# Top-k selection of an attention kernel: threshold search by bits instead of rounds of eight

**Trace summary.** How to read it: one execution, slowest core, us unless ns; L and a number is a source line. 1 busy time by engine, 2 the same in 40 slices (tenths; PEclk the granted TensorE clock), 3 DMA queues, 4 the chain that set the end, 5 groups by cost and what they waited for, 6 DMA issues and landing times.

```text
span 1109.6 us, 15924 instructions
## 1 busy us (share of the span) xinstructions
PE 1018.4 (92%) x5658; PEld 902.2 (81%) x5658; DVE 821.3 (74%) x1463; ACT 504.3 (45%) x845; POOL 382.5 (34%) x247
## 2 busy tenths in 40 slices
PE   5989897899999999999999996887988799999995
PEld 3679766799999999999999995666766678888873
DVE  1577699999998899999999995556766527543345
ACT  4433365421122677777765235566766524111111
POOL 0122365412111355555557461234232423222120
PEclk9989999999999999999999998899999999999998
DMA  9612001123233222222222532233331337233221
GB/s 296 201 43 68 19 1 41 40 86 110 79 99 106 60 82 82 82 71 73 82 77 90 166 122 82 67 90 95 95 96 37 97 87 237 61 116 97 78 67 57
DMA packets 128277, 100.74 MB, mean 91 GB/s; under 512 B 12176, under 2 KB 119200, under 8 KB 128224
## 3 DMA queue, kind: packets, MB, share of 16 engines
q1 hardware_dynamic: 128224, 100.04, 30.5%
HBM read 74.04 MB, written 25.99 MB: 90 GB/s over the span
## 4 chain that ended last, share of the span: by engine, by line
PE 53%; DVE 23%; issue 14%; ACT 5%; DMA 2%; SPq 1%; DVEq 1%; POOL 0%; ACTq 0%
PE ps L573 16%; PE ps L575 15%; PE ps L574 15%; DVE scores L2035 6%; DVE best L2031 5%; DVE hidden L2079 2%; PE ps L1747 2%; DVE conv L2057 2%; PE ps L1477 2%; DVE scores L1995 2%; PE ps L1462 1%; DVE pt_lo L2196 1%; ACT pt_hi L1386 1%; DVE mult L2074 1%; DMA q_raw<-q_scratch 1%
## 5 line engine op out<-in xcount | busy, mean ns | idle before, releaser
L573 PE MATMUL ps<-h_hi,w_hi 128*128 128x364 f32 (+1 forms) x984 | 326.1, 331 | 4.8 <-DVE h_lo L1933 4.1
L574 PE MATMUL ps<-h_lo,w_hi 128*128 128x364 f32 (+1 forms) x984 | 324.9, 330 | 0.0
L575 PE MATMUL ps<-h_hi,w_lo 128*128 128x364 f32 (+1 forms) x984 | 324.8, 330 | 0.0
L895 POOL TENSOR_TENSOR w_lo<-w_raw,w_hi 128x1024 fp32r<-128x1024 f32 (+1 forms) x41 | 101.4, 2474 | 318.1 <-ACT w_hi L1088 235.9
L573 PEld LDWEIGHTS ps<-h_hi,w_hi 128*128 128x128 f32 (+1 forms) x984 | 185.2, 188 | 6.5 <-issue 4.2
L574 PEld LDWEIGHTS ps<-h_lo,w_hi 128*128 128x128 f32 (+1 forms) x984 | 185.3, 188 | 1.4
L575 PEld LDWEIGHTS ps<-h_hi,w_lo 128*128 128x128 f32 (+1 forms) x984 | 185.0, 188 | 0.7
L2035 DVE MATCH_REPLACE8 scores<-best,scores 128x512 f32<-128x512 f32 (+6 forms) x204 | 172.3, 856 | 0.0
L2031 DVE MAX8 best<-scores 128x8 f32<-128x512 f32 (+6 forms) x204 | 162.8, 859 | 1.8
L2196 DVE TENSOR_TENSOR pt_lo<-ps,pt_hi 128x512 fp32r<-128x512 f32 (+2 forms) x82 | 53.5, 656 | 69.1 <-ACT pt_hi L1386 68.7
L1103 ACT ACTIVATE stage<-ps 128x364 f32<-128x364 f32 (+1 forms) x66 | 29.7, 473 | 142.9 <-PE ps L575 135.1
(11 more groups left out here) (245 smaller groups left out, 2011.1 us busy)
## 6 DMA issues: line engine op xcount, KB each, us to landing
w_raw<-in_w_in SPq DMA_DIRECT2D x40, 512.0 KB, 4.6
w_mod_raw<-in_w_mod SPq DMA_DIRECT2D x8, 1024.0 KB, 12.3
y_raw<-y_scratch SPq DMA_DIRECT2D x16, 512.0 KB, 4.2
wo_raw<-in_w_out SPq DMA_DIRECT2D x10, 512.0 KB, 5.1
q_scratch<-stage SPq DMA_DIRECT2D x8, 546.0 KB, 3.6
y_scratch<-y_a SPq DMA_DIRECT2D x8, 546.0 KB, 3.6
zb_scratch<-stage SPq DMA_DIRECT2D x8, 546.0 KB, 4.2
x_in<-in_x_prompt SPq DMA_DIRECT2D x8, 512.0 KB, 8.2
```

Of the source, the lines that this page charges most:

```text
L573: nc.tensor.matmul(out, w_part_hi, x_hi, start=first, stop=False)
L574: nc.tensor.matmul(out, w_part_hi, x_lo, start=False, stop=False)
L575: return nc.tensor.matmul(out, w_part_lo, x_hi, start=False, stop=last)
L895: pool.tensor_tensor(w_lo[:, slot, :, 0:width], w_raw[:, slot, :, 0:width], f32(w_hi[:, slot, :, 0:width]), ALU.subtract).then_inc(w_lo_do ...
```

**Starting point.**

- median time: 1107.9 us
- the profiled execution's own span: 1109.6 us
- PE busy: 1018.4 us (92%)
- DVE busy: 821.3 us (74%)
- ACT busy: 504.3 us (45%)
- POOL busy: 382.5 us (34%)
- chain that ended last: PE 53%, DVE 23%, issue 14%, ACT 5%

**Reference program.**

```python
def dsa_block(q, iq, iw, q_pos, k_all, v_all, ik_all, topk):
    neg = jnp.finfo(jnp.float32).min
    adm = (key_pos[None, :] // CHUNK) <= (q_pos[:, None] // CHUNK)
    s = jnp.einsum('bthd,bsd->bths', iq.astype(jnp.float32), ik_all.astype(jnp.float32))
    score = jnp.einsum('bths,bth->bts', jax.nn.relu(s), iw.astype(jnp.float32))
    score = jnp.where(adm[None], score, neg)
    _, idx = lax.top_k(score, topk)
    ...
    kg = jax.vmap(lambda kk, ii: kk[ii])(k_all, idx)
    vg = jax.vmap(lambda vv, ii: vv[ii])(v_all, idx)
    logits = jnp.einsum('bthgd,btkhd->bthgk', qg, kg) * (HEAD_DIM ** -0.5)
    p = jax.nn.softmax(logits, axis=-1)
    return jnp.einsum('bthgk,btkhd->bthgd', p, vg)

def layer(...):
    u = hn @ w_in
    xa, za, q, k, v, zb, iq, ik, iw = jnp.split(u, IN_OFFSETS, axis=-1)
    xa_c, conv_new = causal_conv(xa, conv_buf, conv_w, conv_b)
    h, h_last = rg_lru(xa_c, h0, w_r, b_r, w_i, b_i, lru_lambda, reset_first)
    ya = rms_norm(h, g_a) * silu(za)
    ...
    yb = rms_norm(ob, g_b) * silu(zb)
    y = jnp.concatenate([ya, yb], axis=-1) @ w_out
    x_out = x + gate[:, None] * y
```

**Change tried.** For each row the k-th largest score is found as a bit pattern. A first pass counts the scores that are at least zero; rows whose k-th score is negative are searched with negated scores. Then for each of 31 bits one `tensor_scalar` over the row compares with the trial threshold and sums the result (`accum_out`), and two small operations on all columns settle the bit. The output of the counting pass goes to `bias` (bfloat16) and is overwritten later. At the end `rank_ties` writes the mask of each tile with seven passes, among them a `tensor_tensor_scan` that numbers the keys equal to the threshold. No selection lies in the index stage. 21 bits come before the recurrence, the rest and the ranking between its steps; the loops over steps become straight code. The attention is unchanged.

```diff
-SHARED_ROUNDS = TOPK_S // 8
-Q_ROUNDS = 12
-TOPK_ROUNDS = TOPK_P // 8
-LAST_ROUNDS = 3
-FIRST_TILES = (7, 6)
-FIRST_ROUNDS = (7, 7, 7, 6, 6, 6)
-FIRST_SELECTION = 1 + max(units_before(u) for u, (i, _, _) in enumerate(INDEX_UNITS) if i in FIRST_TILES)
-BEFORE_LRU = (ROUND_ONE_TILES, (5, 4, 3, 2))
-EARLY = (5, 4, 3, 2)
-LATE = ((7, 6), (7, 6, 3, 2))
-PER_STEP = 2 * (len(EARLY) + sum(len(tiles) for tiles in LATE))
+TOP_BIT = 30
+BITS_BEFORE_LRU = 21
+WIDE, NARROW = (7, 6), (5, 4, 3, 2, 8)
+PICK_TILES = WIDE + NARROW
+WIDE_COLS, NARROW_COLS = slice(0, len(WIDE)), slice(len(WIDE), len(PICK_TILES))
+PICK_PARTS = TOP_BIT + 2 + len(PICK_TILES)
+DOUBLE_SLOTS = (9, 11, 13)
+def parts_in(slot):
+    first = BITS_BEFORE_LRU + slot + sum(d < slot for d in DOUBLE_SLOTS)
+    return range(first, min(first + 1 + (slot in DOUBLE_SLOTS), PICK_PARTS))
+def wanted(i):
+    return TOPK_P if i < NT - 1 else TOPK_S
 ...
-                v += 1 - FIRST_SELECTION
-                if v == 0:
-                    dve.wait_ge(index_added, FIRST_SELECTION)
-                    for tile in FIRST_TILES:
-                        mask(tile)
-                    dve.wait_ge(masked, len(FIRST_TILES))
-                if v > 0 and v % 3 == 0 and v // 3 <= 2 * len(FIRST_ROUNDS):
-                    step = v // 3 - 1
-                    tile = FIRST_ROUNDS[step // 2]
-                    w = scores[:, score_at(tile):score_at(tile) + keys_of(tile)[1]]
-                    b = best[:, tile - 2, :]
-                    dve.wait_ge(select, step + 1)
-                    if step % 2 == 0:
-                        V.max(b, w).then_inc(select, 1)
-                    else:
-                        V.match_replace(w, b, w, TAKEN).then_inc(select, 1)
             dve.wait_ge(index_added, DVE_UNITS)
             dve.wait_ge(pool_added, 2 * POOL_UNITS)
             for i in ROUND_ONE_TILES:
-                if i not in FIRST_TILES:
-                    mask(i)
+                mask(i)
             dve.wait_ge(masked, len(ROUND_ONE_TILES))
 ...
-                w = {i: (scores[0:tile_at(i)[1], score_at(i):score_at(i) + keys_of(i)[1]],
-                         best[0:tile_at(i)[1], min(i, 8) - 2, :]) for i in tiles}
-                dve.wait_ge(select, before)
-                V.memset(held, 0.0)
-                for i in tiles:
-                    V.max(w[i][1], w[i][0]).then_inc(select, 1)
-                dve.wait_ge(select, before + len(tiles))
-                V.memset(held, 0.0)
-                for i in tiles:
-                    V.match_replace(w[i][0], w[i][1], w[i][0], TAKEN).then_inc(select, 1)
-            n_select = 1 + 2 * len(FIRST_ROUNDS)
-            with dve.Fori(0, Q_ROUNDS) as i:
-                select_round(INDEX_TILES, i * 14 + n_select)
-            n_select += 14 * Q_ROUNDS
             V.memset(padded[:, 0:3], 0.0).then_inc(taps, 1)
+            count, sign, sign2, short, top = (pick[:, n, :] for n in range(5))
+            cut, flip = thr[:, 0, :], thr[:, 1, :]
+            chosen = [2]
+            counted = {}
+            def choose(ins):
+                chosen[0] += 1
+                ins.then_inc(select, 1)
+                return chosen[0]
+            def tile_scores(i):
+                return scores[0:tile_at(i)[1], score_at(i):score_at(i) + keys_of(i)[1]]
+            def cell(t, i):
+                j = PICK_TILES.index(i)
+                return t[0:tile_at(i)[1], j:j + 1]
+            def tally(i, limit, start, op=ALU.is_ge):
+                r, n = tile_at(i)[1], keys_of(i)[1]
+                counted[i] = choose(V.tensor_scalar(bias[0:r, bias_at(i):bias_at(i) + n], tile_scores(i), limit, start, op, ALU.add,
+                                                    accum_out=cell(count, i)))
+            for i in PICK_TILES:
+                tally(i, 0.0, -float(wanted(i)))
+            dve.wait_ge(select, chosen[0])
+            cols = slice(0, len(PICK_TILES))
+            choose(V.tensor_scalar(sign2[:, cols], count[:, cols], 0.0, 2.0, ALU.is_ge, ALU.mult))
+            dve.wait_ge(select, chosen[0])
+            choose(V.tensor_scalar(sign[:, cols], sign2[:, cols], -1.0, None, ALU.add))
+            dve.wait_ge(select, chosen[0])
+            for i in PICK_TILES:
+                n = keys_of(i)[1]
+                choose(V.tensor_scalar(cell(short, i), cell(sign, i), 0.5 * (n + 1) - wanted(i), -0.5 * (n + 1),
+                                       ALU.mult, ALU.add))
+            for i in PICK_TILES:
+                choose(V.tensor_scalar(tile_scores(i), tile_scores(i), cell(sign, i), None, ALU.mult))
+            dve.wait_ge(select, chosen[0])
+            def settle(bit, cols, part):
+                if part == 0:
+                    choose(V.tensor_scalar(flip[:, cols], count[:, cols], 0.0, float(1 << bit), ALU.is_lt, ALU.mult))
+                else:
+                    choose(V.scalar_tensor_tensor(cut[:, cols], flip[:, cols], (1 << bit) >> 1, cut[:, cols],
+                                                  ALU.bitwise_xor, ALU.bitwise_xor))
+            settled = {"wide": 0, "narrow": 0}
+            def bit_step(bit):
+                limit = lambda i: f32(cell(cut, i))
+                dve.wait_ge(select, settled["wide"])
+                tally(7, limit(7), cell(short, 7))
+                if bit < TOP_BIT:
+                    dve.wait_ge(select, counted[8])
+                    settle(bit + 1, NARROW_COLS, 0)
+                    half = chosen[0]
+                tally(6, limit(6), cell(short, 6))
+                if bit < TOP_BIT:
+                    dve.wait_ge(select, half)
+                    settle(bit + 1, NARROW_COLS, 1)
+                    settled["narrow"] = chosen[0]
+                dve.wait_ge(select, settled["narrow"])
+                tally(5, limit(5), cell(short, 5))
+                dve.wait_ge(select, counted[6])
+                settle(bit, WIDE_COLS, 0)
+                half = chosen[0]
+                tally(4, limit(4), cell(short, 4))
+                dve.wait_ge(select, half)
+                settle(bit, WIDE_COLS, 1)
+                settled["wide"] = chosen[0]
+                for i in (3, 2, 8):
+                    tally(i, limit(i), cell(short, i))
+            def last_bits():
+                dve.wait_ge(select, counted[8])
+                settle(0, NARROW_COLS, 0)
+                dve.wait_ge(select, chosen[0])
+                settle(0, NARROW_COLS, 1)
+                dve.wait_ge(select, chosen[0])
+                choose(V.tensor_tensor(top[:, cols], f32(cut[:, cols]), sign[:, cols], ALU.mult))
+                dve.wait_ge(kv_out[0], 64)
+                dve.wait_ge(kv_out[1], 64)
+            def rank_ties(i):
+                r, n = tile_at(i)[1], keys_of(i)[1]
+                x, t = tile_scores(i), cell(top, i)
+                out = bias[0:r, bias_at(i):bias_at(i) + n]
+                eq, rank = tie_eq[0:r, 0:n], tie_rank[0:r, 0:n]
+                choose(V.tensor_scalar(x, x, cell(sign, i), None, ALU.mult))
+                dve.wait_ge(select, chosen[0])
+                choose(V.tensor_scalar(out, x, t, -float(wanted(i)), ALU.is_gt, ALU.add, accum_out=cell(count, i)))
+                choose(V.tensor_scalar(eq, x, t, None, ALU.is_equal))
+                dve.wait_ge(select, chosen[0])
+                choose(V.tensor_tensor_scan(rank, ones[0:r, 0:1].broadcast_to([r, n]), eq, cell(count, i),
+                                            ALU.mult, ALU.add))
+                dve.wait_ge(select, chosen[0])
+                choose(V.scalar_tensor_tensor(eq, rank, 0.0, eq, ALU.is_le, ALU.mult))
+                dve.wait_ge(select, chosen[0])
+                choose(V.tensor_tensor(out, out, eq, ALU.add))
+                dve.wait_ge(select, chosen[0])
+                V.tensor_scalar(out, out, 0.0, BIAS, ALU.is_equal, ALU.mult).then_inc(bias_done, 1)
+            def pick_part(n):
+                if n <= TOP_BIT:
+                    bit_step(TOP_BIT - n)
+                elif n == TOP_BIT + 1:
+                    last_bits()
+                else:
+                    rank_ties(PICK_TILES[n - TOP_BIT - 2])
+            for n in range(BITS_BEFORE_LRU):
+                pick_part(n)
 ...
             def lru_step(i, last):
-                select_round(EARLY, i * PER_STEP + n_select)
+                for n in parts_in(2 * i):
+                    pick_part(n)
 ...
-                done = 2 * len(EARLY)
-                for tiles in LATE:
-                    select_round(tiles, i * PER_STEP + (n_select + done))
-                    done += 2 * len(tiles)
+                for n in parts_in(2 * i + 1):
+                    pick_part(n)
             other_taps(0)
-            for tiles in BEFORE_LRU:
-                select_round(tiles, n_select)
-                n_select += 2 * len(tiles)
-            with dve.Fori(0, 7) as i:
-                lru_step(i, False)
-            lru_step(7, True)
-            n_select += PER_STEP * KT
+            for i in range(8):
```

(65 more changed lines are left out.)

**Estimate beforehand.** The prediction took TensorE to bound the kernel. From 1107.9 us it took 11 us for the index stage and 7.4 us for the start of the attention, giving 1089.5; it said 1089 us, range 1078 to 1099.

**Outcome.** Change in run time: +2.6%.

The changed kernel takes 1137.33 us (median, 1135.95 to 1138.22) beside 1108.16 us for the kernel before on the same chips: ratio 1.0265, 95% interval 1.0239 to 1.0292. It is slower by 2.65%; 1089 us was forecast.

A forecast was written before the change was run, and what follows sets the result against it.

The forecast's parts named there:

- TensorE bounds the kernel: In the recurrence TensorE is busy 235.00 of 235.00 us, with 222.85 us of VectorE work beside it.
- both terms: Gains for TensorE: 11 us in the index stage and 7.4 us at the start of the attention.
- TensorE's waits for relu: Index stage, 150 to 225 us: removing six selection rounds would save 10 to 12 of 15.0 us of waits.
- waits for the first probabilities: Start of the attention: TensorE's one 7.4 us wait would go, since the mask would be ready well before.
- together 240 to 250 us, 100 less: VectorE's new selection: 190 us of bits, 5 of sign passes, some 45 of ranking, against about 350 before.
- 5.9 was forecast: VectorE's bit search: 5.9 us a bit with small operations, a summed column priced like max8 (1223 ns for 1024).
- 45 was estimated: VectorE's ranking at the end of the selection: some 45 us, given as an estimate.
- Most of the selection is hidden, and VectorE time saved there is worth nothing in itself: In the recurrence selection runs beside a fully busy TensorE, so VectorE time saved there gains nothing in itself.
- The strongest way to the other side: Summed passes at 12 us a bit hold up recurrence and attention: 80 us more, 1177 us; slower by over 0.5%: 0.05.

**Why the prediction was wrong.**

The main cause: the bit search takes almost as much of VectorE's time as the rounds of eight did, and it stands where VectorE had no time to spare. The recurrence needs a step of VectorE in every 28.9 us of TensorE's work; with the new selection between the steps they took 31.5 to 40.1 us. TensorE stood 37.1 us in waits that the kernel before doesn't have (22.9 us for the low part of the convolution, 14.2 us at the head of the recurrence). Measured by the start times of the same matmuls in both traces, TensorE was 9.0 us ahead of the kernel before behind the index stage, lost 16.0 us at the head of the recurrence and 29.6 us in it, and won back 9.8 us from the attention on: 26.8 us more in sum. A part of the extra load is a wait of small VectorE operations for GpSimd: with one intermediate word moved to PSUM, and nothing else changed, the kernel took 1123.8 instead of 1137.3 us.

- **That TensorE bounds the kernel, and that selection reaches it in the index stage and at the start of the attention: right, and both terms had nearly the right size.** TensorE's waits for relu fell from 15.0 to 8.6 us (10 to 12 us less was forecast, 6.4 measured), and its schedule came 9.0 us ahead there. The waits for the first probabilities fell from 10.7 to 3.6 us (7.4 forecast, 7.1 measured), and the schedule gained 9.8 us from there on. The last ranking ended at 633 us, and the first probabilities came at 704. That this term came out in full is partly luck, since TensorE reached the attention 36.6 us late and found its other inputs ready as well: in the best order of the parts (below), where it came early, it waited 4.3 us for the queries there, and 5.6 us were gained. With the old rounds kept, and only the six of the index stage moved behind the recurrence, TensorE was as far ahead (9.8 us) and lost it all waiting at the attention (1110.6 us). With the ten highest of the 31 bits left out and the rest well placed, the kernel took 1095.2 us, 13.8 us less than before, of 18.4 that the two terms promised. These terms needed VectorE to keep up everywhere else.

- **The step that failed: "together 240 to 250 us, 100 less".** The search and the ranking were priced at 240 to 250 us of VectorE against about 350 before. Measured in the changed kernel: 10 us for the first count and the signs, 157.1 us for 21 bits before the recurrence, 105.5 us for the ten behind them (20.4 to 21.9 us for each two between the steps), and 62.9 us for the seven rankings, all from start times: about 335 us. That is some 15 us less than before instead of 100. Of the 95 us between 240 and 335 (27, 53 and 18 us, within rounding):
  - A counting pass with a summed output and two per-row operands costs more than max8. It takes 1328 ns for 1024 columns and 667 for 384, max8 1223 and 543, and a read of the accumulator follows (79 ns). A bit is 6.76 us undisturbed, 5.9 was forecast: 27 us over 31 bits.
  - The operations that settle a bit, two columns or five wide, wait for whole operations of GpSimd. Undisturbed they take 0.15 us; in the changed kernel they take 0.3 to 0.87 us on average and up to 2.4. The four groups of them sum to 75.5 us, and 124 of them at 0.15 would be 19: 57 us of waiting. By start times, which is the share of the 95 us, it is 53 us (262.6 us for 31 bits, less 31 times 6.76). The forecast had no such term. With the intermediate word in PSUM for the bits between the steps they took 0.16 us beside the same GpSimd work.
  - The ranking has seven passes, among them a scan and others that wait for GpSimd in the same way: 62.9 us where 45 was estimated. The 45 was a fair price for it undisturbed: the tile of 640 keys, which met no wait, took 5.2 us, which would be an estimated 39 us for the 4,800 columns of all seven. With the passes that order the ties left out, and the mask kept, the kernel took 1117.9 us, 19.5 us less, and the three steps with rankings fell from 34.3, 40.1 and 33.6 to 28.2, 28.4 and 25.4 us.

- **"Most of the selection is hidden, and VectorE time saved there is worth nothing in itself": right for time saved, and the reverse was not checked.** VectorE was busy 222.85 of 235 us in the recurrence. A step of the recurrence has 28.9 us; its own VectorE work takes 11.1 (427.4 to 438.5 us, without a wait in it), which leaves 17.8. Two undisturbed bits (13.5 us) fit, two that wait for GpSimd (20.4 to 21.9 us) don't. The forecast never set the selection's time in a step against the room in that step.

- **The place of the parts.** The first convolution now followed 21 bits and began at 372 us, and at 359 us in the kernel before; TensorE, which came earlier from the index stage, stood from 367.5 to 381.8 us. Putting the convolution in front of the last three bits took that stall away and gained 6.5 us, while the waits inside the recurrence grew from 22.9 to 30.0 us: half of the stall was only the first sight of VectorE's overload. With the convolution back in its first place but six of the seven tiles ranked behind the recurrence the kernel took 1119.4 us.

- **The strongest way to the other side was named, and mis-sized.** It was the summed pass at twice max8's price, which would hold up the recurrence and the attention. The price was 1.09 times max8's (1328 beside 1223 ns). The recurrence was held up even so, by a bit that costs a little more than priced, by waits for another engine and by the order; the attention was not.

The waits alone, 37.1 - 6.4 - 7.1 = 23.6 us, don't add up to the 26.8 us between the two profiled spans, and the split by start times says where they fall short. In the recurrence 22.9 us of waits cost 29.6 us. Behind the longest wait, 9.4 us up to 613.16 us, the first matmul took 0.67 us and the next eleven 0.50 to 0.51, instead of 0.33. The granted clock was 1.00 from 600 to 605 us, 0.70 from 605 to 610 and 0.50 from 610 to 615, which is the lower of the two levels (1.2 and 2.4 GHz); TensorE had stood still from 603.7 us. At the head of the recurrence it was the same: 0.58 on average from 370 to 380 us and 0.74 in the next 10 us. So a wait here cost more than its own length.

The version that follows from this (the word in PSUM, the convolution after 18 bits, 19 bits before the recurrence, two parts in each of seven steps, six rankings behind it) took 1097.2 us, 1.1% less than the kernel before (ratio 0.9892, interval 0.9871 to 0.9913). With the word back in SBUF the same order took 1111.0 us, and with the word in PSUM but 21 bits before the recurrence and four rankings behind it 1111.1 us. Both the word and the order are needed; how much of the order's part is the two bits and how much the two rankings was not separated.

The Trainium skill, page "SBUF — State Buffer", section "Who interferes with whom", says that VectorE and GpSimd share a pair of SBUF ports; that a VectorE `tensor_scalar` in a two-port mode, or a VectorE instruction with two SBUF inputs beside a GpSimd operation that reads SBUF, contends for it, and that the one which issues second waits for the whole of the other; and that the form of `tensor_scalar` that also writes out its accumulator does not take the pair. The traces agree: settling operations of both kinds end with GpSimd's, and counting passes keep their 1.33 us. No row shows which mode the `tensor_scalar` ran in. The page "VectorE: DVE Perf Modes", section "Why PSUM operands drop a tier", says that the two-port mode needs both SBUF read ports and that any PSUM operand rules it out; that a PSUM output frees the small `tensor_scalar` from the wait (0.16 us) agrees with it.

**What to carry to other kernels.**

When work is moved between the steps of another engine's loop, price it per step against the room of that step, not as a sum over the kernel: here 20.4 to 21.9 us of bits and 11.1 us of recurrence met a period of 28.9. Beside a busy GpSimd, price the waits of small VectorE operations too: here GpSimd was busy 110 of the 235 us of the recurrence, and the 42 settling operations from 376 us on took 47.2 us, about 1 us each more than their 0.15. One intermediate in PSUM took these waits away. Where a change that should help makes a kernel slower, look first at where its parts lie: the same selection, in another order and with one word elsewhere, was 1.1% faster than the kernel that it had made 2.65% slower.

**What the runs showed of the hardware.**

- A five-column operation of VectorE that takes 0.15 us undisturbed took up to 2.44 us beside GpSimd. The wait lasts to the end of GpSimd's operation: 43 of the 124 settling operations, two or five columns wide, took more than 0.25 us, and each ended 0.01 to 0.03 us behind one of GpSimd's. max8 and match_replace in the kernel before do not show this: a match_replace of 128x1024 began at 407.68 us, inside a GpSimd operation on two inputs (406.86 to 409.39 us), and took its usual 1.21 us, and the 32 of 128x640 take 0.80 to 0.81 us each, 12 of them begun inside a GpSimd operation. So the old selection never paid for this and the new one did.
- The kernel before already had the same wait: `tensor_scalar` on 128x64 took 863 ns on average beside 809 ns for 128x1028. Six of the eight took 0.30 to 0.31 us; the other two took 2.52 and 2.54 us, ending at 65.4 and 73.2 us, where a GpSimd `h_lo` ended too (62.27 and 70.07 us, 3.1 us each).
- After 9.4 us without a matmul TensorE's granted clock was at 0.50 of full speed, and eleven 364-column matmuls in a row took 0.50 to 0.51 us instead of 0.33.
- The counting pass costs 1.03 ns a column (1328 less 667 ns, over 640 columns) and 0.27 us fixed with two per-row operands. With constants in their place it took 1.21 us for 1024 columns, 0.12 us less.
